# Four full token tiles and separate fp32 products for the sample rows in the wide projection blocks

### What is the reference?

```python
mod = jnp.dot(jax.nn.silu(c), w_ada[l]) + b_ada[l]              # 2048 x 12288
sh1, sc1, g1, sh2, sc2, g2 = jnp.split(mod[:, None, :], 6, axis=-1)
h = rmsnorm(x, g_mix[l]) * (1 + sc1) + sh1
z = jnp.dot(h, w_in[l])
zq, zk, zv, zu, gq, gk, gv, gg, ga = jnp.split(z, split_idx, axis=-1)
# A) attention over a window of 128; B) causal pooling; C) gated linear attention:
#    state S = exp(b_last) * S + k^T v over all the tokens before
mix = jnp.concatenate([o_a, o_b, o_c], axis=-1)
x = x + g1 * jnp.dot(mix, w_out[l])
h2 = rmsnorm(x, g_ffn[l]) * (1 + sc2) + sh2
gate, up = jnp.split(jnp.dot(h2, w_gu[l]), 2, axis=-1)
x = x + g2 * jnp.dot(jax.nn.silu(gate) * up, w_down[l])
y = rmsnorm(x, g_final)
```

### What was edited?

The wide blocks go over four tiles of 128 tokens (448 prior and 64 own prompt tokens in one array `HH`/`HL`), and the 4 sample rows are multiplied in fp32 with the raw panel, four products into four column groups for two panels, as the modulation panels are. The four partial sums are added by a small matmul (`fold`) and copied into place. The raw panel is still needed when the low part is made, so that the low parts of wide panels go to three buffers of their own (`WX`), and both raw buffers of a pair are released with its fp32 products. The panels of wide blocks stand in adjacent pairs in the stream. The kept tokens of the tiles change with this (`HELD`), and the gate and decay steps behind follow them.

```diff
-TILES = ((PRIOR, ROWS_N, ROWS_N), (320, P, P), (192, P, P), (64, P, P), (0, ROWS_N, 64))
+TILES = ((PRIOR, ROWS_N, ROWS_N), (320, P, P), (256, P, P), (128, P, P), (0, P, P))
+HELD = (slice(0, ROWS_N), slice(64, P), slice(0, P), slice(0, P), slice(0, P))
+SAMPLE = 4
...
-        if group >= 0 and at in places:
-            out.append(("wide0", 4 // PK * group + places.index(at)))
+        if group >= 0 and at == places:
+            out += [("wide0", 4 // PK * group), ("wide0", 4 // PK * group + 1)]
...
-    work = [(x, 0) for x in whole("kvu0", "kvu1", *WIDE[1:])]
+    wide = whole(*WIDE[1:])
+    work = [((x,), 0) for x in whole("kvu0", "kvu1")] + [((x, y), 0) for x, y in zip(wide[::2], wide[1::2])]
...
-N_FIRST, WIDE_AFTER = 9, ((9, 13), (5, 7))
+N_FIRST, WIDE_AFTER = 9, (9, 5)
...
+for _k, _b in enumerate(WIDE):
+    beside(LAST[_b] + (2 if _k < 3 else 0), f"fold{_k}")
...
+    def low(n):
+        if n in WIDE_PANELS:
+            return WX[WIDE_PANELS.index(n) % N_WX]
+        return WL[n % RAW]
...
             d.wait_ge(S["w_hi"], s + 1)
-            d.tensor_tensor(WL[n % RAW][:, 0:w], RW[n % RAW][:, 0:w], WH[s % HIS][:, 0:w].bitcast(F32), ALU.subtract)\
+            if n in WIDE_PANELS[N_WX:]:
+                panel_done(d, WIDE_PANELS[WIDE_PANELS.index(n) - N_WX])
+            d.tensor_tensor(low(n)[:, 0:w], RW[n % RAW][:, 0:w], WH[s % HIS][:, 0:w].bitcast(F32), ALU.subtract)\
...
+            if b in WIDE:
+                at = P * (3 - t)
+                return HH, HL, slice(at, at + P)
...
+        def sample(n, b, i):
+            for j in range(4):
+                at = n_of(b, i - 1 + j // PK) % RAW
+                mm = e.matmul(acc_bank((b, SAMPLE))[32 * j:32 * j + 32, 0:WIDE_W], HS[:, PK * (i - 1) + j, :],
+                              RW[at][:, WIDE_W * (j % PK):WIDE_W * (j % PK) + WIDE_W], start=(i == 1),
+                              stop=(i == panels_of(b) - 1))
+                if j % PK == PK - 1:
+                    mm.then_inc(S["used"], 1)
...
+                if b in WIDE and t == SAMPLE:
+                    if i % 2:
+                        sample(n, b, i)
+                    return
...
             e.wait_ge(*acc_sem("wide3", 4))
+            e.wait_ge(*side_sem("fold3"))
...
+        def fold(x):
+            out = bank(f"fold{x}")
+            e.wait_ge(*acc_sem(WIDE[x], SAMPLE))
+            e.wait_ge(S["fold_made"], 1)
+            done(e.matmul(out[OWN_P:ROWS_N, 0:WIDE_W], FD[:, :], WS[:, :], start=True, stop=True))
```

More of the change, by code:

```diff
@@ L33 @@
 NX = SEQ + DEC_T
+NH = PRIOR + OWN_P
 WIN, HD, KVH, GRP = 128, 64, 2, 4
@@ L64 @@
 WIDE_N = GV_AT + GH * DV
-WIDTH = {"kvu0": 384, "kvu1": 384} | {b: WIDE_N // len(WIDE) for b in WIDE}
+WIDE_W = WIDE_N // len(WIDE)
+WIDTH = {"kvu0": 384, "kvu1": 384} | {b: WIDE_W for b in WIDE}
 KV_N = 2 * KVH * HD + 4
@@ L108, in array_columns @@
         return 4 * NB * PK // 4
+    if block in WIDE:
+        return 13 * PK * WIDE_W
     return 3 * PK * sum(width_of(block, t) for t in range(ALL_TILES.get(block, 1)))
@@ L124, in stream @@
         places = WIDE_AFTER[group == 3]
-        if group >= 0 and at in places:
-            out.append(("wide0", 4 // PK * group + places.index(at)))
+        if group >= 0 and at == places:
+            out += [("wide0", 4 // PK * group), ("wide0", 4 // PK * group + 1)]
     steps = [sum(step_columns(s) for s in STEPS.get(n, ())) for n in range(len(OWN) + 1)]
-    work = [(x, 0) for x in whole("kvu0", "kvu1", *WIDE[1:])]
-    work += [(x, steps[n] + steps[n + 1]) for n, x in enumerate(OWN[:N_IN])]
+    wide = whole(*WIDE[1:])
+    work = [((x,), 0) for x in whole("kvu0", "kvu1")] + [((x, y), 0) for x, y in zip(wide[::2], wide[1::2])]
+    work += [((x,), steps[n] + steps[n + 1]) for n, x in enumerate(OWN[:N_IN])]
     ada = whole(*ADA[N_FIRST:])[:-BEFORE_OUT - COVER]
-    array = sum(array_columns(b) + more for (b, _), more in work) + sum(array_columns(b) for b, _ in ada)
-    dma = sum(WIDTH.get(b, NB) for (b, _), _ in work) + NB * len(ada)
+    array = sum(array_columns(b) for u, _ in work for b, _ in u) + sum(more for _, more in work)
+    array += sum(array_columns(b) for b, _ in ada)
+    dma = sum(WIDTH.get(b, NB) for u, _ in work for b, _ in u) + NB * len(ada)
     a = d = 0
[L135 to L138, removed]
+    for unit, more in work:
+        out += unit
+        a += sum(array_columns(b) for b, _ in unit) + more
+        d += sum(WIDTH.get(b, NB) for b, _ in unit)
         while ada and d * array < 1.25 * a * dma:
@@ L215, in side_engine @@
 def side_engine(step):
-    by_act = ("gaT", "kT", "qT", "pt", "pd", "br", "b", "bl", "dec", "qdT", "kdT", "S0", "o", "gf")
+    by_act = ("fold", "gaT", "kT", "qT", "pt", "pd", "br", "b", "bl", "dec", "qdT", "kdT", "S0", "o", "gf")
     return "side_act" if step.rstrip("0123456789") in by_act or step in ("S0a", "S0b", "oa", "ob") else "side_dve"
@@ L239 @@
 RAW, HIS, AHEAD = 9, 6, 4
+N_WX = 3
+WIDE_PANELS = [n for n, (b, _) in enumerate(PANELS) if b in WIDE]
 BESIDE_H2 = [AT["gate0", k] for k in range(AHEAD - COVER, AHEAD)]
@@ L310, in program @@
     a_at = spot[0]
-    HH = sb("HH", [P, KT, PRIOR], F32R)
+    HH = sb("HH", [P, KT, NH], F32R)
     xp_at = spot[0]
-    XP = sb("XP", [P, KT, PRIOR])
-    HL = sb("HL", [P, KT, PRIOR], F32R, at=xp_at)
+    XP = sb("XP", [P, KT, NH])
+    HL = sb("HL", [P, KT, NH], F32R, at=xp_at)
+    WX = [sb(f"WX{i}", [P, PK * WIDE_W], F32R) for i in range(N_WX)]
+    HS = sb("HS", [P, KT, 32])
+    WS = sb("WS", [P, WIDE_W])
+    FD = sb("FD", [P, DEC_T])
     a_end = spot[0]
@@ L383, in program @@
     names = (
-        "const_in c_in b_g1_in b_g2_in gate_w_in late_in xtok_in gfin_in cs_zero c_silu ga_ones used w_hi w_lo w_lo_pool "
+        "const_in c_in b_g1_in b_g2_in gate_w_in late_in xtok_in gfin_in cs_zero c_silu hs_zero h_sample fold_made ga_ones used w_hi w_lo w_lo_pool "
         "square_a square_g square_own ss_mm rstd1 xn mod_done h_scaled aff_own aff1 h_hi h_lo ada_rows "
@@ L450, in _ @@
         for n in range(4):
-            sp.dma_start(XP[:, 4 * n:4 * n + 4, :], ins["x_t"][:, 4 * n:4 * n + 4, :]).then_inc(x_in[n], 16)
+            sp.dma_start(XP[:, 4 * n:4 * n + 4, 0:PRIOR], ins["x_t"][:, 4 * n:4 * n + 4, :]).then_inc(x_in[n], 16)
         for n, (b, _) in enumerate(PANELS):
@@ L473, in _ @@
         g.memset(CS[:, :, :], 0.0).then_inc(S["cs_zero"], 1)
+        g.memset(HS[:, :, :], 0.0).then_inc(S["hs_zero"], 1)
         for k in range(0, KT, 2):
@@ L477, in _ @@
                 g.wait_ge(S["ss_mm"], k - 3)
-            g.tensor_tensor(SQ[k % 4][:, :], XP[:, k, :], XP[:, k, :], ALU.mult).then_inc(S["square_g"], 1)
+            g.tensor_tensor(SQ[k % 4][:, :], XP[:, k, 0:PRIOR], XP[:, k, 0:PRIOR], ALU.mult).then_inc(S["square_g"], 1)
         g.wait_ge(S["ss_mm"], KT)
@@ L573, in evacuate @@
                 elif b in WIDE:
-                    x = WIDTH[b] * WIDE.index(b)
-                    copy(W[t][0:r, x:x + WIDTH[b]], src[:, 0:WIDTH[b]], "acc_act")
+                    y = WIDE.index(b)
+                    x = slice(WIDE_W * y, WIDE_W * y + WIDE_W)
+                    src = acc_bank((b, t))[:, 0:WIDE_W]
+                    if t == SAMPLE:
+                        if y:
+                            side_done(a, f"fold{y - 1}")
+                        copy(WS[:, :], src, "acc_act")
+                    elif t == 0:
+                        a.activation(W[0][0:OWN_P, x], src[P - OWN_P:P, :], ACT.Copy)
+                        copy(W[1][HELD[1], x], src[0:P - OWN_P, :], "acc_act")
+                    else:
+                        copy(W[t + 1][:, x], src, "acc_act")
                 else:
@@ L594, in squares @@
                     a.wait_ge(S["ss_mm"], k - 3)
-                copy(SQ[k % 4][:, :], XP[:, k, :], "square_a", ACT.Square)
+                copy(SQ[k % 4][:, :], XP[:, k, 0:PRIOR], "square_a", ACT.Square)
         def rms1():
@@ L607, in h_parts @@
             a.activation(HOH[:, k, :], XO[:, k, :], ACT.Copy)
+            a.activation(HH[:, k, PRIOR:NH], XO[:, k, 0:OWN_P], ACT.Copy)
             for x in (2 * g, 2 * g + 1):
                 a.wait_ge(S["aff1"], 2 * x + 2)
-                copy(HH[:, 2 * x:2 * x + 2, :], XP[:, 2 * x:2 * x + 2, :], "h_hi")
+                copy(HH[:, 2 * x:2 * x + 2, 0:PRIOR], XP[:, 2 * x:2 * x + 2, 0:PRIOR], "h_hi")
         def read(step, *pairs, func=ACT.Copy, **kw):
@@ L623, in by_head, with folded @@
             return x[:, 0:4 * n].rearrange("p (h t) -> p h t", t=n)
+        def folded(x):
+            step = f"fold{x}"
+            read(step, (W[0][OWN_P:ROWS_N, WIDE_W * x:WIDE_W * x + WIDE_W], side_bank(step)[OWN_P:ROWS_N, 0:WIDE_W]))
         def gate_in(x):
-            step, c = f"gaT{x}", (slice(320, NX), slice(0, 320))[x]
+            step, c = f"gaT{x}", (slice(384, NX), slice(0, 384))[x]
             a.wait_ge(S["ga_ones"], 1)
@@ L645, in gate @@
         def gate(t):
-            x = AB[t][0:TILES[t][2], :]
-            r = TILES[t][2]
```

(90 more changed lines are left out.)

### What does the profiler show before the change?

One profiled execution on the slowest core, in us unless ns is written; L12 is line 12 of the kernel. 1 busy time (PEld: TensorE's weight loads), 2 busy tenths in 40 slices (PEclk: granted clock), 3 DMA queues, 4 the chain that ended last, 5 costly groups with the idle time before them and its releaser, 6 DMA issues.

```text
span 1049.2 us, 11499 instructions; the slowest of 8 cores (1037.9 to 1049.2 us)
## 1 busy us (share of the span) xinstructions
PE 926.5 (88%) x4473; PEld 542.4 (52%) x4473; DVE 543.7 (52%) x585; ACT 479.6 (46%) x581; POOL 42.4 (4%) x47
## 2 busy tenths in 40 slices
PE   1956788999899997999999979999999999989896
PEld 0433456766676763335455636544555554545553
DVE  0252223411111112445358868887878787877875
ACT  1211113411212113534356647767767676666764
POOL 1100000000000003000012300000000000000000
PEclk9967888999999998599799979999999999999998
DMA  8898887997899999798258959999999999999994
GB/s 278 274 314 287 265 282 224 295 295 260 269 280 312 303 289 301 235 300 263 92 177 293 328 185 315 339 330 325 337 328 336 325 343 325 333 335 328 330 332 145
DMA packets 84716, 301.85 MB, mean 288 GB/s; under 512 B 9860, under 2 KB 10145, under 8 KB 84592
## 3 DMA queue, kind: packets, MB, share of 16 engines
q1 hardware_dynamic: 83030, 296.87, 86.9%
q0 software_dynamic: 1344, 4.01, 1.4%
q10 hardware_dynamic: 288, 0.23, 0.1%
HBM read 299.21 MB, written 1.93 MB: 287 GB/s over the span
## 4 chain that ended last, share of the span: by engine, by line
PE 59%; DMA 26%; DVE 6%; ACT 6%; issue 3%; SPq 0%; ACTq 0%; DVEq 0%
DMA RW<-in_weights 26%; PE PB L1160 15%; PE PB L1162 13%; PE PB L1161 13%; PE PB L1110 7%; DVE WL L800 3%; ACT WH L546 3%; PE PB L1206 2%; PE PB L1170 1%; PE PB L1216 1%; PE PB L1344 1%; PE PB L1214 1%; ACT RWS L549 1%; DVE X L984 1%; PE PB L1307 1%
## 5 line engine op out<-in xcount | busy, mean ns | idle before, releaser
L800 DVE TENSOR_TENSOR WL<-RW,WH 128x1024 fp32r<-128x1024 f32 (+2 forms) x370 | 439.9, 1199 | 301.4 <-ACT WH L546 296.1
L546 ACT ACTIVATE WH<-RW 128x1024 fp32r<-128x1024 f32 (+2 forms) x376 | 385.1, 1031 | 325.2 <-DMA RW<-in_weights 321.3
L1160 PE MATMUL PB<-WH,H2H 128*68 128x512 f32 x352 | 143.3, 407 | 12.7 <-DVE WL L800 8.4
L1162 PE MATMUL PB<-WL,H2H 128*68 128x512 f32 x352 | 139.3, 396 | 0.0
L1161 PE MATMUL PB<-WH,H2L 128*68 128x512 f32 x352 | 139.2, 395 | 0.0
L1110 PE MATMUL PB<-RW,CS 128*32 128x512 f32 x768 | 105.2, 647 | 14.7 <-DMA RW<-in_weights 14.7
L1160 PE MATMUL PB<-WH,HH 128*128 128x388 f32 (+2 forms) x272 | 92.6, 341 | 0.0
L1161 PE MATMUL PB<-WH,HL 128*128 128x388 f32 (+2 forms) x272 | 92.5, 340 | 0.0
L1162 PE MATMUL PB<-WL,HH 128*128 128x388 f32 (+2 forms) x272 | 92.2, 339 | 0.0
L1160 PEld LDWEIGHTS PB<-WH,H2H 128*68 128x68 f32 x352 | 48.8, 139 | 68.2 <-DVE WL L800 37.9
L1160 PE MATMUL PB<-WH,AH 128*68 128x512 f32 x176 | 71.5, 406 | 11.4 <-DVE WL L800 11.1
(11 more groups left out here) (217 smaller groups left out, 743.5 us busy)
## 6 DMA issues: line engine op xcount, KB each, us to landing
RW<-in_weights SPq DMA_DIRECT2D x520, 512.0 KB, 9.0
RW<-in_weights SPq DMA_DIRECT2D x32, 388.0 KB, 7.6
RW<-in_weights SPq DMA_DIRECT2D x16, 384.0 KB, 8.1
XP<-in_x_t SPq DMA_DIRECT2D x4, 896.0 KB, 13.4
XO<-in_x_own_t SPq DMA_DIRECT2D x1, 664.0 KB, 6.3
SS<-in_gla_state POOLq DMA_DIRECT2D x1, 512.0 KB, 11.1
XTK<-in_x_own POOLq DMA_DIRECT2D x1, 512.0 KB, 5.5
out_gla_prompt<-S POOLq DMA_DIRECT2D x1, 512.0 KB, 5.5
```

The lines of the kernel that those rows point to most:

```text
L546: a.activation(WH[s % HIS][:, 0:w], RW[n % RAW][:, 0:w], ACT.Copy).then_inc(S["w_hi"], 1)
L800: d.tensor_tensor(WL[n % RAW][:, 0:w], RW[n % RAW][:, 0:w], WH[s % HIS][:, 0:w].bitcast(F32), ALU.subtract)\
L1160: e.matmul(out, h[:, k, cols], wh, start=first, stop=False)
L1162: mm = e.matmul(out, h[:, k, cols], wl, start=False, stop=last)
```

### What were the times without the change?

| | before |
|---|---|
| time, median of 2 runs | 1047.14 us (1046.96 to 1047.31) |
| profiled execution: its own time / span of its slowest core | 1050.98 / 1049.2 us |
| spans of the 8 cores | 1037.9 to 1049.2 us |
| PE / PE weight loads / DVE / ACT / POOL busy | 926.5 / 542.4 / 543.7 / 479.6 / 42.4 us |
| moved by DMA, mean rate | 301.85 MB, 288 GB/s |
| chain that ended last | PE 59%, DMA 26%, DVE 6%, ACT 6%, issue 3% |

### What was predicted before the run?

PE was taken to lead from 165 to 400 us, the weight stream close behind. Gains of 1 + 14 us less 3 us gave 12 us, so 1035 us, between 1021 and 1047.

### Faster or slower?

New time over old: 1.0416, so slower.

The changed kernel takes 1092.28 us (median of 11 runs) where the kernel before takes 1047.29 us (median of 10): slower by 4.2%, ratio 1.0416 with a 95% interval of 1.0387 to 1.0446. Medians are over all runs, ratios over the fast ones alone, since in a few runs the cores of a die show a lower granted clock and the time is some per cent longer.

The account below looks back on a forecast made before the run.

Parts of the forecast that it names:

- What a pair saves on PE: In wide1 to wide3, a pair loses twelve matmuls (2.1 us) and gains 0.7 us of fp32 products, saving 1.4 us.
- the stream would follow PE at the rate of a full queue: 165 to 400 us: PE's net 14 us counts as time; at 302 GB/s the stream needs 220, 15 us less.
- The modulation part ahead: The earlier, transfer-led part, where the four pairs of wide0 stand: 1 us of gain.
- The folds: Wide blocks: one more fp32 product per block and, for the last, a copy ahead of the gate give back some 3 us.
- PE's gain lengthens the wait for the first panel behind the wide blocks: At 406 us PE waits 15.4 us for a panel; PE's late gains lengthen that wait, 3 us off.
- The adverse case: Pairs hold both raw buffers, the ring of nine fills, splits come late; 1.5 us lost per pair, about 1055 us.

### Why was the prediction wrong?

The kernel was forecast at 1035 us, 1.2% faster, and took 1092 us, 4.2% slower than before. The main cause is the order of the weight stream: wide panels in adjacent pairs, with modulation panels gathered in runs of 6 to 16 between them, on a ring of nine buffers. With the new products kept, and the order and the release by single panels of the kernel before put back, the time was 1049.8 us, 0.9991 of before; with the order alone put into the kernel before it was 1075.1 us beside 1051.0.

- **What a pair saves on PE: right.** 10.8 us before, less twelve matmuls of 0.18 us, plus some 0.7 us of fp32 products, was forecast as 9.4 us. The trace has 9.4 us, 0.67 of it for the fp32 products.
- **That the stream would follow PE at the rate of a full queue: the step that failed.** The sum took 14 us of PE's saving as time and let the weight stream run at up to 302 GB/s, as from 350 to 400 us before. It ran at 242 GB/s from 165 to 400 us, where the kernel before had 283; with the order alone put into the kernel before it ran at 255. The rate that a full queue reaches was taken for the rate that the ring would let it have. A round was one wide panel and 2 to 4 modulation panels, and nine buffers held about two rounds; it became two wide panels and 6 or 8 modulation panels, and nine buffers hold about one. So the queue stands while PE works on the pair (share 0.10 from 261 to 267 us), and PE stands when it has run through the modulation panels (idle 5.07 us ahead of 273 us), where before each hid the other. Both orders follow from the diff and were not written out.
- **The modulation part ahead, counted as 1 us of gain: wrong.** With 12 or 16 modulation panels between pairs the DMA share there fell from 0.88 to 0.73 from 67 to 165 us, and the first wide block ends 13 us late.
- **The folds, counted as some 3 us with the other added work: too small.** PE waits 8.9 us ahead of the four folds, some 2 us each, for a copy that ScalarE makes behind five others. Sixteen pairs at 1.4 us save 22 us.
- **That PE's gain lengthens the wait for the first panel behind the wide blocks, counted as 3 us off: not seen.** That wait is 15.4 us before, 13.5 us after the change, and 15.2 us with the new products in the old order.
- **The adverse case: the right mechanism at far less than its price.** It said that a pair holds both raw buffers and asks for nine microseconds of PE at a stretch, that the ring of nine fills and that the queue stops and starts; it put the end at about 1055 us, 8 us over before, and held slower by over 2% for a chance of 0.03. The loss is 44 us. The joint release, which it named, makes some 15 us of it (with release by single panels in the same order the ratio is 1.0274 against 1.0416). The new order, which it named only by the nine microseconds and not by the modulation panels gathered between the pairs, makes some 30 us.

What the saving on PE would be worth without the new order stays open. With the order put back and each wide panel making its own fp32 products, the time is that of before within 0.35%; but in that form a panel saves only 0.24 us, some 6 us over 24 panels, and the folds take as much.

That the ring is what binds was tested by itself: one more raw buffer, at the cost of a buffer of high parts, brought some 27 us back (ratio 1.0156, from 1.0416). The Trainium skill, page "Perfetto Trace Analysis", section "Optimization Strategy", reads a gap that repeats through a stretch, on the engine that should be full, as a possible lack of buffers for the next tile. By that reading the trace of the changed kernel agrees: PE stood 3.95 us ahead of 250 us and 5.07 us ahead of 273 us, and one more buffer brought the gain above.

The waits also cost clock. After the idle time ahead of 273 us PE's granted clock was 0.50 (1.2 GHz) until 279 us, and the first wide product took 0.69 us instead of 0.44; over 165 to 400 us the mean is 0.88 where it was 0.99. The Trainium skill, page "TensorE: Matmul & The Clock Gate", section "HAM oscillation — how this bites in real kernels", describes a matmul kernel whose waits for DMA throttle PE anew ahead of each tile; this trace agrees, with 0.50 behind the waits that end at 250 and at 273 us. How much of the 44 us is clock and how much is waiting was not separated. With the pairs kept and each panel releasing itself, the clock from 165 to 400 us was 0.96 to 0.99 on the eight cores, beside 0.98 to 0.99 before, and the kernel still took 2.7% longer: in that stretch the order costs time without costing clock.

### What carries over to other kernels?

When a change regroups a stream that runs through a ring of buffers, write out the new order and count the panels of one round against the ring: where a round grew here from half the ring to all of it, the queue and PE stopped hiding each other, with the same bytes to move and less work for PE.

Look at the DMA share of the stretch, and of short windows in it, rather than at the waits of the queue. With the new order alone put into the kernel before, the waits of the queue summed to 292 us from 67 to 440 us against 290, and the longest was 9.1 us against 10.0; the share still fell from 0.90 to 0.84 from 165 to 400 us, and the kernel took 24 us longer.

Price what a saving brings along by the engine that it waits for. A pair saved 1.4 us of PE, as forecast, but the four folds that came with it made PE wait 8.9 us for copies on ScalarE.

### What did the runs show of the hardware?

The cores of one execution end further apart after the change. All eight run the same number of instructions and move the same bytes; in the profiled executions their spans lay between 1037.9 and 1049.2 us before and between 1054.2 and 1086.6 us after. In the runs that the ratios use, the slowest core ended 9 to 18 us behind the fastest before, 19 to 32 us after, and 10 to 22 us with the new products in the old order; which core is slowest differs between runs. What sets the cores apart was not tried.

The stream does not make up for a stop by a higher rate than it had before. In windows of 3 us from 228 to 300 us on the slowest core, the highest rate is 416 GB/s after and 411 GB/s before. What differs is the number of windows under 60 GB/s: seven of 24 after, one before.
